# A two-block transformer kernel on one core: input in quarters, a split statistic, an early bank take, and softmax scaling on ScalarE

**Profile.** One profiled execution on the slowest core, in us unless ns is written; L12 is line 12 of the kernel. 1 busy time (PEld: TensorE's weight loads), 2 busy tenths in 40 slices (PEclk: granted clock), 3 DMA queues, 4 the chain that ended last, 5 costly groups with the idle time before them and its releaser, 6 DMA issues.

```text
span 1939.0 us, 23277 instructions
## 1 busy us (share of the span) xinstructions
PE 1901.5 (98%) x8887; PEld 1569.6 (81%) x8887; DVE 994.7 (51%) x1507; ACT 519.8 (27%) x1037; POOL 1271.9 (66%) x1036
## 2 busy tenths in 40 slices
PE   7999999999999999999999999999999999999997
PEld 5777778888888888888888878888799888888886
DVE  5877768873452213137876783222765652123124
ACT  5666544331121102022344332111322211011012
POOL 5454369887777766677543446777787777677663
PEclk9999999999999999999999999999999999999999
DMA  5222123343333333333222322332533333333321
GB/s 168 77 77 68 47 70 105 93 120 97 94 93 98 98 98 98 98 98 94 80 55 66 87 61 77 98 98 71 152 103 109 94 98 95 97 93 97 97 82 60
DMA packets 341313, 177.38 MB, mean 91 GB/s; under 512 B 14469, under 2 KB 338219, under 8 KB 341204
## 3 DMA queue, kind: packets, MB, share of 16 engines
q1 hardware_dynamic: 338978, 173.14, 31.0%
q10 hardware_dynamic: 2226, 2.76, 0.7%
HBM read 173.75 MB, written 2.13 MB: 91 GB/s over the span
## 4 chain that ended last, share of the span: by engine, by line
PE 92%; DVE 5%; ACT 1%; issue 1%; DMA 0%; DVEq 0%; SPq 0%; ACTq 0%
PE bank L682 27%; PE bank L678 27%; PE bank L680 27%; PE bank L777 2%; PE bank L800 2%; PE bank L766 1%; PE bank L746 1%; PE bank L1031 1%; PE bank L1030 1%; PE bank L1029 1%; DVE aPR L1790 1%; PE bank L1095 1%; DVE aPR L1788 1%; PE bank L1115 1%; DMA XTOK<-in_x 0%
## 5 line engine op out<-in xcount | busy, mean ns | idle before, releaser
L618 POOL TENSOR_TENSOR WL<-RAW,WH 128x512 fp32r<-128x512 f32 (+2 forms) x662 | 901.6, 1382 | 27.6
L614 POOL TENSOR_SCALAR WH<-RAW 128x1024 fp32r<-128x1024 f32 (+3 forms) x331 | 360.8, 1090 | 609.7 <-PE bank L682 546.9
L678 PE MATMUL bank<-HH,WH 128*128 128x512 f32 x1560 | 616.8, 395 | 4.5 <-DVE XR L1873 4.5
L682 PE MATMUL bank<-HH,WL 128*128 128x512 f32 x1560 | 615.7, 395 | 0.0
L680 PE MATMUL bank<-HL,WH 128*128 128x512 f32 x1560 | 615.6, 395 | 0.0
L678 PEld LDWEIGHTS bank<-HH,WH 128*128 128x128 f32 x1560 | 293.9, 188 | 64.9 <-issue 9.4
L682 PEld LDWEIGHTS bank<-HH,WL 128*128 128x128 f32 x1560 | 293.7, 188 | 60.4 <-issue 3.3
L680 PEld LDWEIGHTS bank<-HL,WH 128*128 128x128 f32 x1560 | 293.9, 188 | 58.7 <-issue 3.1
L1950 DVE TENSOR_TENSOR X<-X,bank 128x512 f32<-128x512 f32 x80 | 55.0, 687 | 208.9 <-PE bank L682 208.9
L678 PE MATMUL bank<-UH,WH 128*128 128x512 f32 x256 | 99.6, 389 | 0.0
L680 PE MATMUL bank<-UL,WH 128*128 128x512 f32 x256 | 99.6, 389 | 0.0
(11 more groups left out here) (401 smaller groups left out, 3087.6 us busy)
## 6 DMA issues: line engine op xcount, KB each, us to landing
RAW<-in_w_in SPq DMA_DIRECT2D x107, 512.0 KB, 3.5
RAW<-in_w_up SPq DMA_DIRECT2D x32, 512.0 KB, 3.9
RAW<-in_w_down SPq DMA_DIRECT2D x32, 512.0 KB, 3.8
RAW<-in_w_ffn_gate SPq DMA_DIRECT2D x22, 512.0 KB, 3.6
RAW<-in_w_ffn_up SPq DMA_DIRECT2D x22, 512.0 KB, 3.7
RAW<-in_w_xkv SPq DMA_DIRECT2D x16, 512.0 KB, 3.7
RAW<-in_w_ffn_down SPq DMA_DIRECT2D x16, 512.0 KB, 3.8
RAW<-in_w_proj_attn SPq DMA_DIRECT2D x8, 512.0 KB, 3.9
```

The lines of the kernel that those rows point to most:

```text
L614: nc.gpsimd.tensor_scalar(WH[:, s, 0:k, :], RAW[:, s, 0:k, :], 1.0, 1.0, ALU.mult, ALU.mult).then_inc(S_[f"hi_made{s}"], 1)
L618: nc.gpsimd.tensor_tensor(WL[:, s, half, :], RAW[:, s, half, :], WH[:, s, half, :].bitcast(F32), ALU.subtract).then_inc(S_[f"unit_cut{s}"], 1)
L678: mm(psum[s][:, 0:n], WH[:, s, k, :], hi(k), start=(k == 0), stop=False)
L682: last = mm(psum[s][:, 0:n], WL[:, s, k, :], hi(k), start=False, stop=(k == tiles - 1))
```

**Starting point.**

- time, median of 2 runs: 1939.81 us (1939.27 to 1940.35)
- the profiled execution: 1940.84 us, its span 1939.0 us, granted TensorE clock 0.997
- PE busy: 1901.5 us, 98%
- DVE busy: 994.7 us, 51%
- ACT busy: 519.8 us, 27%
- POOL busy: 1271.9 us, 66%
- chain that ended last: PE 92%, DVE 5%, ACT 1%, issue 1%

**Computes.**

```python
def rmsnorm(x, g):
    y = x32 * lax.rsqrt(jnp.mean(jnp.square(x32), axis=-1, keepdims=True) + EPS)
    return (y * g).astype(x.dtype)
...
h = rmsnorm(x, norm_mix_g[l]); proj = jnp.einsum('bsd,de->bse', h, w_in[l])
q, k, v, xr, gr, g_attn, g_rnn = jnp.split(proj, offs, axis=-1)
...
p = jax.nn.softmax(logits, axis=-1)                # first block, 8 heads of two maps
attn = p[:, :, 0] - lam * p[:, :, 1]
out = jnp.einsum('bhqk,bkhe->bqhe', attn, v)
out = rmsnorm(out, subln_g) * (1.0 - lambda_init)  # per head, over 128 features
...
p = jax.nn.softmax(logits, axis=-1)                # forget heads (4 pairs)
...
m = jnp.maximum(logits.max(axis=-1), sink_l); p = jnp.exp(logits - m[..., None])
p = p / (p.sum(axis=-1) + jnp.exp(sink_l - m))[..., None]   # banded heads (4 pairs)
```

**Patch.**

1. x is loaded in four quarters of 256 features (512 KB), the first of them ahead of the first weight unit. TensorE's order at the start: tiles 0 and 1 are transposed first, then, from chunk 1 on, tile e + 1 after the query product of chunk e.
2. The squares of OR are cut into OSH (ScalarE, one more Copy) and OSL (VectorE, one more subtraction), and the sum over features is two fast products with `onesr` in place of the float32 product. TensorE has it after t = 2 in place of t = 1; ScalarE's root moves from after t = 1 to after t = 2. The subtraction stands on VectorE after the row maximum of t = 0 of the next head; after the last head it stands at the end.
3. In the last head VectorE takes bank 0 to XR after the cut of the second transposed part, ahead of the output norm.
4. In the forget and banded heads VectorE only inverts the sums (semaphore `f_inverse`); ScalarE multiplies the probabilities, two Copy activations with a scale for each i: after the exponential of t = 3, 5 and 7 for i = 0, 1, 2, and at the end for i = 3.
5. A few semaphores are merged (`brow_stored` with `mem_landed`, the two `_zeros`).

```diff
-            def load_x(half):
-                sp.dma_start(XTOK[:, :, half * S:(half + 1) * S],
-                             x[:, half * S:(half + 1) * S].rearrange("(t p) d -> p t d", p=P)
-                             ).then_inc(S_[f"x_landed{half}"], 16)
-
+            def load_x(part):
+                own = slice(part * 2 * P, (part + 1) * 2 * P)
+                sp.dma_start(XTOK[:, :, own], x[:, own].rearrange("(t p) d -> p t d", p=P)
+                             ).then_inc(S_[f"x_landed{part}"], 16)
+
+            load_x(0)
             load("qkv", 0, 0, cols(w["w_in"], 0))
-            load_x(0)
-            load_x(1)
+            for part in range(1, 4):
+                load_x(part)
...
                     run(steps, share[0][t] if kind is KIND1 else share[0])
-                    if t == 1 and late_stat:
+                    if t == 2 and late_stat:
                         late_stat()
...
-            for e in range(4):
+            for e in range(2):
                 x_transposed(e)
             queries0, keys0 = from_h("qkv", 0, 0, cut_of("n1")), from_h("qkv", 0, 1)
             for e in range(DC):
                 run(queries0, 3)
-                if e < 4:
-                    x_transposed(e + 4)
+                if 1 <= e < 7:
+                    x_transposed(e + 1)
...
-                pe.wait_ge(S_["a_o_sq"], h + 1)
-                stat("a", n, ones[:], M1["SQ"][:, 2, :])
+                pe.wait_ge(S_["a_o_sq"], 3 * h + 3)
+                pe.wait_ge(S_["a_stat_free"], n)
+                mm(STAT[:], onesr[:], M1["OSH"][:], start=True, stop=False)
+                mm(STAT[:], onesr[:], M1["OSL"][:], start=False, stop=True).then_inc(S_["a_stat"], 1)
...
                 def after(t):
-                    if t == 1 and h:
+                    if t == 2 and h:
                         rsqrt_stat("a", 3 * h + 1, 1.0 / P, M1["RQ"][:, 2, :])
...
                 A(M1["SQ"][:, 2, :], M1["OR"][:], ACT.Square).then_inc(S_["a_o_sq"], 1)
+                act.wait_ge(S_["a_o_sq"], 3 * h + 1)
+                A(M1["OSH"][:], M1["SQ"][:, 2, :], ACT.Copy).then_inc(S_["a_o_sq"], 1)
...
+            def scale_probs(kind, h, i):
+                act.wait_ge(S_["f_inverse"], 4 * h + i + 1)
+                at, wide = kind.offset(i), (i + 1 - kind.first(i)) * P
+                for part in range(2):
+                    p = M2["PR"][:, part, at:at + wide]
+                    last = A(p, p, ACT.Copy, scale=RS[:, 2 * i + part:2 * i + part + 1])
+                last.then_inc(S_["f_probs"], 1)
+
             def fox(h, last):
-                exps("f", M2, KIND_FOX, h, lambda: v_hi2("f"))
+                def after(t):
+                    if t in (3, 5, 7):
+                        scale_probs(KIND_FOX, h, t // 2 - 1)
+
+                exps("f", M2, KIND_FOX, h, lambda: v_hi2("f"), after)
+                scale_probs(KIND_FOX, h, NB - 1)
...
+                    if n == 1 and last:
+                        own.mark(V.memset(XR[:, 0:3], 0.0))
+                        conv_take(("first", 0, 0))
...
+                if last:
+                    out_sq_lo1(h)
+
+            def out_sq_lo1(h):
+                dve.wait_ge(S_["a_o_sq"], 3 * h + 2)
+                V.tensor_tensor(M1["OSL"][:], M1["SQ"][:, 2, :], M1["OSH"][:].bitcast(F32), ALU.subtract
+                                ).then_inc(S_["a_o_sq"], 1)
...
-                        lambda i: scale_probs(M2, KIND_FOX, i, SUM[:, 2 * i:2 * i + 2]),
-                        between)
+                        lambda i: V.reciprocal(RS[:, 2 * i:2 * i + 2], SUM[:, 2 * i:2 * i + 2]),
+                        between, done="_inverse")
...
-                    return scale_probs(M2, KIND_SWA, i, two)
+                    return V.reciprocal(RS[:, 2 * i:2 * i + 2], two)
```

More of the change, by code:

```diff
@@ L231, in program @@
         ones = sb("ones", [P, P])
+        onesr = sb("onesr", [P, P], F32R)
         ABOVER = sb("ABOVER", [P, P], F32R)
@@ L306, in attention_memory @@
                 m["OR"] = sb(tag + "OR", [P, S])
+                m["OSH"], m["OSL"] = sb(tag + "OSH", [P, S], F32R), sb(tag + "OSL", [P, S], F32R)
             return m
@@ L588, in clear_keys @@
             def clear_keys(tag, M, zeros):
-                nc.gpsimd.memset(zeros, 0.0).then_inc(S_[tag + "_zeros"], 1)
-                pool.wait_ge(S_[tag + "_zeros"], 1)
+                nc.gpsimd.memset(zeros, 0.0).then_inc(S_["zeros"], 1)
+                pool.wait_ge(S_["zeros"], {"a": 1, "f": 2}[tag])
                 for part in range(2):
@@ L712, in x_transposed @@
             def x_transposed(e):
-                if e % 4 == 0:
-                    pe.wait_ge(S_[f"x_landed{e // 4}"], 16)
+                if e % 2 == 0:
+                    pe.wait_ge(S_[f"x_landed{e // 2}"], 16)
                 if e >= 4:
@@ L1247, in _ @@
                 if e == 3:
-                    act.wait_ge(S_["x_landed0"], 16)
-                    act.wait_ge(S_["x_landed1"], 16)
+                    for part in range(4):
+                        act.wait_ge(S_[f"x_landed{part}"], 16)
                 if e in (3, 4, 5, 7):
@@ L1507, in swa @@
                       ).then_inc(S_["s_sink"], 1)
+                    if t in (3, 5, 7):
+                        scale_probs(KIND_SWA, h + 4, i - 1)
+                scale_probs(KIND_SWA, h + 4, NB - 1)
                 if h < 2:
@@ L1665, in probs_lo, with softmax @@
                                 M["TH"][:, n % 2, 0:wide].bitcast(F32), ALU.subtract).then_inc(S_[tag + "_pt_lo"], 1)
-            def softmax(tag, M, kind, h, row_max, v_lo, combine, between=None):
+            def softmax(tag, M, kind, h, row_max, v_lo, combine, between=None, done="_probs", second=None):
                 for i in range(NB):
@@ L1673, in softmax @@
                         row_max(t, part, i, WORK[t % 2][:, 0:wide]).then_inc(S_[tag + "_row_max"], 1)
+                        if t == 0 and second:
+                            second()
                         if t == 0 and kind is not KIND_SWA:
@@ L1700, in _ @@
             own.link(V.tensor_copy(identr[:], ident[:]))
+            dve.wait_ge(*once("ones_made"))
+            own.link(V.tensor_copy(onesr[:], ones[:]))
             dve.wait_ge(*once("gain_done"))
@@ L1816, in _, with conv_take @@
             dve.wait_ge(*once("lam_taken"))
+            def conv_take(unit):
+                take(*unit, lambda bank: V.tensor_tensor(XR[:, 3:S + 3], bank[:], RSTD[:], ALU.mult))
             def head1(h, last):
@@ L1828, in head1 @@
                 dve.wait_ge(S_[f"bias_landed{h % 2}"], 16 * (h // 2 + 1))
-                softmax("a", M1, KIND1, h, row_max1, v_lo1, combine1, between)
+                softmax("a", M1, KIND1, h, row_max1, v_lo1, combine1, between,
+                        second=(lambda: out_sq_lo1(h - 1)) if h else None)
                 if not last:
@@ L1871, in conv1 @@
             def conv1(n, unit):
-                take(*unit, lambda bank: V.tensor_tensor(XR[:, 3:S + 3], bank[:], RSTD[:], ALU.mult))
+                if n:
+                    conv_take(unit)
                 s, c = units.use(*unit)
@@ L1929, in _ @@
             dve.wait_ge(S_["a_qk_lo"], 32)
-            own.link(V.memset(XR[:, 0:3], 0.0))
+            own.wait()
             conv1(0, ("first", 0, 0))
@@ L2056, in row_max2 @@
                 return V.tensor_reduce(NMAX[:, t:t + 1], bank, AX.X, ALU.max, negate=True)
-            def scale_probs(M, kind, i, sums):
-                own.link(V.reciprocal(RS[:, 2 * i:2 * i + 2], sums))
-                at, wide = kind.offset(i), (i + 1 - kind.first(i)) * P
-                for part in range(2):
-                    p = M["PR"][:, part, at:at + wide]
-                    ins = V.tensor_scalar(p, p, RS[:, 2 * i + part:2 * i + part + 1], None, ALU.mult)
-                    if part == 0:
-                        own.link(ins)
-                return ins
             def decay_rows(h):
@@ L2166, in between @@
                         take(*conv_unit(h + 1, 0), scaled(CB))
-                softmax("f", M2, KIND_SWA, h + 4, row_max_sink, None, normalise, between)
+                softmax("f", M2, KIND_SWA, h + 4, row_max_sink, None, normalise, between, done="_inverse")
                 for n in range(8):
```

16 lines of the change are left out of this document (9 added, 7 removed).

**After the run.** About level: a run takes 0.30% more time than it did.

| | before | after |
|---|---|---|
| median of the runs, us | 1939.67 (11 runs, 1938.93 to 1941.15) | 1946.10 (12 runs, 1942.49 to 1947.38) |
| ratio | | 1.0030, 95% interval 1.0021 to 1.0039 |
| profiled execution, us (span) | 1940.84 (1939.0) | 1946.2 (1944.4) |

What follows compares the result with a forecast made beforehand. TensorE, busy 98% of the span, was taken as the bound, so only its work and few waits count. +9.0 - 2.7 - 2.4 + 1.0 - 1.9 = +3.0 on 1939.81 gave 1942.8 us, range 1937.5 to 1949.5.

Steps and rivals of the forecast that it cites:

- 1 start: Start: first chunk 2.4 us earlier, but five serial links of transpose, HH, HL, product delay the keys; +9.0, bounds +6 and +15.
- 2 heads: First block, heads 1 to 7: two fast products replace the float32 sum, 0.38 us saved a head; -2.7, bounds -3.2 and -1.3.
- 3 after the last head: Behind the first block's last head: idle shrinks from 4.52 to 2.8 us, gates 3.2 earlier; -2.4, bounds -3.2 and -1.5.
- 4 forget heads: Forget heads: transposes wait for ScalarE's scaling, 0.25 us a head for four; +1.0, bounds 0 and +2.6.
- 5 banded heads: Banded heads: VectorE's scalings leave, shortening TensorE's 3.3 us of row-maximum waits; -1.9, between -3.3 (all gone) and 0 (all inherited).
- Rival C: Start: half clock through all five links, if the clock does not rise by chunk 3; +5.9 more, 1948.7; chance 0.17.
- the prediction's own sign of being wrong: First-block heads: the prediction is wrong if a head's period is above 25.9 us; it expected 25.5.
- Rival D: Heads: OSL's subtraction does not fit VectorE's gap, +0.69 in place of -0.38 in seven heads; +7.5, 1950.3; chance 0.10.
- Rival E: Banded heads: the waits are inherited in full, from POOL's port; +1.9, 1944.7; chance 0.13.
- The last step: Span to median: the profiled 1940.84 lies 1.0 above the median, so +3.0 was added to the median 1939.81, giving 1942.8.

Runs made afterwards that it cites:

- experiment 1: Changed kernel with the old start back (x in halves, tiles 0 to 3 transposed first, tile e + 4 behind chunk e): 1935.3 us, 0.9976 of the kernel before.
- experiment 2: Changed kernel, x still in quarters, but tiles 0 to 3 transposed ahead of the first chunk and tile e + 4 behind chunk e: 1933.7 us, ratio 0.9968.
- experiment 3: Changed kernel with tile e + 2 transposed behind chunk e, a lead of two tiles: 1936.4 us, 0.9982 of the kernel before.
- experiment 4: Changed kernel with the one float32 sum of squares back behind t = 1, without OSH and OSL: 1948.0 us, 1.0036 of the kernel before.
- experiment 10: experiment 2 plus forget heads' scaling on VectorE, ten extra matmuls before the gates, AOL later in head 2, statistic behind t = 1 in head 7: 1931.8 us.
- experiment 5: Changed kernel with XR taken and cleared only behind the last head's norm, as before: 1949.4 us, 1.0051 of the kernel before.
- experiment 6: Changed kernel with the forget heads' probabilities scaled by VectorE again, the banded heads' still on ScalarE: 1945.0 us, 1.0027 of the kernel before.
- experiment 8: Changed kernel with ten extra matmuls, results unused, in the wait for XCL ahead of the gates: 1944.9 us, 1.0029 of the kernel before.
- experiment 7: Changed kernel with the banded heads' probabilities scaled by VectorE again, the forget heads' still on ScalarE: 1948.5 us, 1.0042 of the kernel before.
- experiment 9: Changed kernel with the old start (x in halves, tiles 0 to 3 transposed first) plus ten extra matmuls ahead of the gates: 1934.5 us, ratio 0.9972.
- experiment 11: experiment 10 plus fifteen extra transposes of the identity at the start, results unused, while TensorE waits for x: 1931.4 us, 0.9957 of the kernel before.

**Why the prediction was right or wrong.**

| step | predicted | by the traces | what settles it |
|---|---|---|---|
| 1 start | +9.0 | +9.5 | experiments 1 to 3 |
| 2 heads | -2.7 | -1.0, and -0.3 in head 0 | 4, 10 |
| 3 after the last head | -2.4 | -1.5 | 5, 6, 8 |
| 4 forget heads | +1.0 | +0.65 (three of them; the fourth's 0.2 is in step 3) | 6 |
| 5 banded heads | -1.9 | -2.1 | 7 |
| sum | +3.0 | +5.4 (with +0.1 behind them) | |

**The start** was right in mechanism and price: links of 3.0 and 4.1 us were forecast as 3.0 and 4.3, and the keys end at 35.65. Two parts of it nearly cancelled, which is luck: chunk 2 came 1.2 earlier than forecast (14.80, not 16.0; the first chunk 0.9), and two links ran at half clock (14.80 to 18.93 to 23.06), for which the forecast had half of one, so that the five took 17.4 in place of 15.7. Rival C's condition, that the clock does not rise by chunk 3, was met, but its price of 5.9 more was not: the clock rose in chunk 3, and the last three links took 3.0 each. Six profiles with this order of transposes have the parameters between 34.4 and 37.8, with between none and nearly three of the five links at half clock (none in experiment 7, two in the changed kernel); in none were all five slow.

**The heads** are the step that failed. The fast pair does save TensorE 0.40, and in four heads 0.38 arrived, as worked out. The step reckoned with one head as the pattern for seven. In head 2 VectorE collides with POOL's WL; in head 7 the statistic behind t = 2 delays the norm, which the prediction had put at 0.1 and at no price: it is 0.14, on a place where TensorE, 0.38 earlier, has no slack, and with the statistic back behind t = 1 the wait went (experiment 10). In head 1, 0.27 more is waited for a row maximum; why was not tested. That a head can take more than 25.9, the prediction's own sign of being wrong, came true in head 2 (26.20). Rival D did not come: OSL starts 0.2 into the gap and lasts 0.69 in the other heads. But its price is the one seen where POOL is in the way (1.39 in experiment 10).

**After the last head**, the gates came 3.3 earlier as forecast, and the clock's loss was taken as half, a choice that no row supported. It was paid in full in this execution, and not at all in that of experiment 6, with the same wait. The fill, which takes the fall away, gave 0.8 and 1.2 between medians of the 1.6 that it gives in a trace, so half or somewhat more is what an average execution pays.

**Forget and banded heads** are right in size: with the first head's tail the forget heads cost 0.8. For the banded heads the -1.9 was a value picked between nothing and 3.3, so that it came close to 2.1 is in part luck. Rival E was half right: 2.0 of the 2.46 us in head 1 was inherited by the convolution, and 0.53 of TensorE's wait was won all the same. The Trainium skill ("SBUF — State Buffer", "Who interferes with whom") states that a VectorE instruction with two SBUF inputs and a GpSimd one that reads SBUF block each other, and the trace agrees here for the convolution (3.50 against 1.52) and in the heads (1.78 against 0.68); the prediction applied it to part 5 only, and not to the OSL and AOL of part 2, where it speaks against the change.

**The last step**, from the span to the median, was wrong by 1.0. It kept the difference of the two profiled executions; but the 1.0 of the execution before lay, as far as the traces tell, in the landing of x (9.40, against 8.16 in experiment 1), hence in the very term that the change replaces. With 8.2 there, the start costs 9.0 + 1.2, and the sum is 4.2. Of the 3.4 us between forecast and result, 1.0 is this step, 1.4 the heads, 0.9 the time behind the last head and 0.5 the start; the forget and banded heads take 0.4 back.

**What to carry to other kernels.**

A tile that is prepared one step ahead of its use pays the whole chain of transposing and cutting each time; count the links, and keep a lead as long as the chain is in units of the work that can stand in it (here a lead of two tiles took away 8.9 us of 10.9, a lead of four all). Taking time off the bound engine in a loop of heads moves it against engines that did not get faster: read every iteration's rows, since one instruction that another engine blocks can cost more than the edit saves (here 1.1 on one instruction, for 0.38 a head). Where a profile's total stands off the median, find out in which stretch before subtracting it from everything.

**What the runs showed of the hardware.**

- A wait of 2.5 us for XCL came with 3.4 us at 1.2 GHz in five of the seven profiles that have it (the changed kernel and experiments 1, 3, 4 and 7), and with none in two (experiments 2 and 6). In experiments 2 and 10 the clock fell in head 0 instead, behind a wait of 1.6 that the other profiles have there as well. Such a fall cost 1.6 us behind the gates, and nothing where TensorE would wait anyway (29.05 and 29.06 from head 0 to head 1, with and without it).
- Matmuls with unused results in the wait left the clock at 2.4 GHz behind the gates in all four profiles that have them (experiments 8 to 11); of the nine without them, two had it so (2 and 6). That is a strong hint that the wait is the cause, but no proof for each execution.
- A VectorE subtraction of 128x512 with both operands in SBUF took 0.68 us, and 1.39 to 1.78 beside POOL's cut of WL; POOL's cut itself took 2.98 then, and 2.48 to 2.56 in the rows of the start. Each holds up the other.
- The first megabyte of x behind 512 KB of weights let the transposes start at 9.40 in one execution, at 8.16 (experiment 1) and 8.18 (experiment 9) in two others, of kernels with the same loads.
